# Last feed-forward turn taken by thirds of the tokens, its last four weight tiles loaded three times

### What does this kernel compute?

```python
def rms_norm(x, g):
    xf = x.astype(jnp.float32)
    y = xf * lax.rsqrt(jnp.mean(xf * xf, axis=-1, keepdims=True) + RMS_EPS)
    return (y * g.astype(jnp.float32)).astype(x.dtype)

def swiglu(h, w_gu, w_dn):              # D_MODEL 1024, D_FF 2816
    gu = h @ w_gu
    return (jax.nn.silu(gu[..., :D_FF]) * gu[..., D_FF:]) @ w_dn

def layer(x, ...):
    ...
    f = swiglu(rms_norm(x, ng[NORM_FFN_PRE]), w_gu, w_dn)
    x = x + rms_norm(f, ng[NORM_FFN_POST])
    return x, ...
```

### What was edited?

The last turn's first block goes through gate and up as before. Its second block goes by thirds: gate, up and both down products of one third, then the next third. The four weight tiles (gate and up of the second block, the two down tiles) are loaded, split and lowered anew for each third: 14 tiles in the last turn for 6. ScalarE, VectorE and GpSimd do the closing norm of finished thirds between the steps of the next. The squares lie in another place, the first third's mean uses bank 6, and in the second layer's opening the first products come ahead of the statistics of the third third and of the second.

```diff
...
-    SQF = tflat[:, 0:DB * CW].rearrange("p (b t) -> p b t", b=DB)
+    def squares_of_third(c):
+
+        return MIX[:, 0:DB * T].rearrange("p (b t) -> p b t", b=DB)[:, :, chunk(c)]
+
     F_RMS = [SIDE[:, T + 2 + c % 2 * CW:T + 2 + (c % 2 + 1) * CW] for c in range(CH)]
     X_RMS = [SIDE[:, T + 2 + 2 * CW:T + 2 + 3 * CW], tflat[:, DB * CW:(DB + 1) * CW], SIDE[:, T + 2 + 2 * CW:T + 2 + 3 * CW]]
-    X_BANK, F_BANKS = 6, (5, 7, 7)
+    X_BANK, F_BANKS = 6, (6, 7, 7)
     DOWN_BANKS = [6, 7, 0, 1, 2, 3, 4, 5]
...
-            with e.Fori(1, FB // 2) as i:
+            with e.Fori(1, FB // 2 - 1) as i:
                 for f in range(2):
                     gate_up_weights(i * 2 + f)
                 down_weights(i * 2)
+            gate_up_weights(FB - 2)
+            for c in range(CH):
+                gate_up_weights(FB - 1)
+                down_weights(FB - 2)
...
+                SQF = squares_of_third(c)
...
         for l in range(DEPTH):
-            if l == 0:
-                opening(0, 0)
-                x_stat(1)
-            else:
-                x_stat(1)
-                opening(0, 0)
+            opening(0, 0)
+            if l > 0:
+                f_stat(2)
+            x_stat(1)
...
+            def down_third(c):
+
+                for k in range(2):
+                    e.wait_ge(S(f"w_ready{k}"), 1)
+                    e.sem_inc(S(f"w_ready{k}"), -1)
+                    if k == 1:
+                        e.wait_ge(S("g_ready"), 1)
+                        e.sem_inc(S("g_ready"), -1)
+                    for m in range(DB):
                         b = DOWN_BANKS[m]
                         if k == 0:
                             claim(b)
@@ -1556,10 +1581,8 @@
                                            start=(k == 0 and w is WH and g is GH), stop=(k == 1 and g is GL))
                         if k == 1:
                             ins.then_inc(S("down_psum"), 1)
-                        elif m == DB - 1 and c == CH - 1:
+                        elif m == DB - 1:
                             ins.then_inc(S("w0_used"), 1)
-                        if by_block and i == 3:
-                            f_stat(0)

...
-            for f in range(2):
-                gate_up()
-            down(last=True)
+            gate_up()
+            for c in range(CH):
+                if c == CH - 1:
+                    f_stat(0)
+                dense8(0, 0, "gate_psum", chunks=(c,))
+                dense8(1, 3, "up_psum", chunks=(c,))
+                down_third(c)
             f_stat(1)
             if l < DEPTH - 1:
                 x_stat(0)
-            f_stat(2)
+            else:
+                f_stat(2)
...
+            def gains_out(c, *halves):
+                for h in halves:
+                    for b in range(4 * h, 4 * h + 4):
+                        at = G_AT + FFN_POST * DB + b
+                        ins = e.activation(R2[:, b, chunk(c)], R2[:, b, chunk(c)], ACT.Copy, scale=PRM[:, at:at + 1])
+                if 1 in halves:
+                    ins.then_inc(S("gained"), 1)
+
+            def used(s):
                 e.wait_ge(S(f"w{s}_used"), 1)
                 e.sem_inc(S(f"w{s}_used"), -1)
-                if l < DEPTH - 1:
-                    split(s)
+
+            def inner_high(c):
+                e.wait_ge(S("gu_ready"), 1)
+                e.sem_inc(S("gu_ready"), -1)
+                copy(GH[:, 1, chunk(c)], TMP[:, 1, chunk(c)]).then_inc(S("gh_ready"), 1)

...
             half(0)
-            half(1)
+            for c in range(CH):
+                if c == 1:
+                    f_squares(0)
+                elif c == 2:
+                    roots_ahead()
+                    root(F_RMS[0], F_BANKS[0])
+                silu(c)
+                split(0)
+                inner_high(c)
+                used(1)
+                split(1)
+                if c == 1:
+                    gains_out(0, 0)
+                if c < CH - 1:
+                    used(0)
+                    split(0)
+                    if c == 1:
+                        gains_out(0, 1)
+                    used(1)
+                    split(1)
+            f_squares(1)
+            used(0)
+            if l < DEPTH - 1:
+                split(0)
+            gains_out(1, 0, 1)
+            new_squares(0)
+            used(1)
+            if l < DEPTH - 1:
+                split(1)
             roots_ahead()
-            f_squares(0)
-            gains_out(0)
-            f_squares(1)
-            root(F_RMS[0], F_BANKS[0])
-            gains_out(1)
             root(F_RMS[1], F_BANKS[1])
-            new_squares(0)
             f_squares(2)
-            down_split(0)
-            down_split(1)
             if l < DEPTH - 1:
                 root(X_RMS[0], X_BANK)
-                new_squares(1)
                 x_high(0, 0, 1, 2, 3)
-            gains_out(2)
+            gains_out(2, 0, 1)
+            new_squares(1)
             root(F_RMS[2], F_BANKS[2])
...
-            def inner(c):
+            def inner(c, over=CH - 1):
                 e.wait_ge(S("silu_ready"), 1)
                 e.sem_inc(S("silu_ready"), -1)
                 e.wait_ge(S("up_psum"), 1)
                 e.sem_inc(S("up_psum"), -1)
-                if c == CH - 1:
-
+                if c == over:
                     give(e, "w1_used")
...
-                    if (c, m) == (CH - 1, DB - 1):
+                    if m == DB - 1:
...
             half(0)
-            half(1)
-            down_sums(0, *range(DB))
-            third_done()
-            down_sums(1, *range(DB))
-            third_done()
-            down_sums(2, *range(4))
-            out_normed(0, 0)
-            down_sums(2, 4, 5)
-            out_normed(0, 1)
-            down_sums(2, 6, 7)
-            third_done()
+            for c in range(CH):
+                if c == CH - 1:
+                    out_normed(0, 0)
+                lo(0)
+                inner(c, c)
+                inner_low(1, c)
+                lo(1)
+                if c == CH - 1:
+                    out_normed(0, 1)
+                if c < CH - 1 or l < DEPTH - 1:
+                    lo(0)
+                down_sums(c, *range(DB))
+                third_done()
+                if c < CH - 1 or l < DEPTH - 1:
+                    lo(1)
             out_normed(1, 0, 1)
             if l < DEPTH - 1:
                 NEXT = PRMS[:, (l + 1) * PRM_COLS:(l + 2) * PRM_COLS]
-                lo(0)
-                lo(1)
                 x_normed(NEXT, 0, 0, 1, 2, 3)
...
```

More of the change, by code:

```diff
@@ L1538, in gate_up, with down @@
                 dense8(1, 3, "up_psum")
-            def down(last=False):
+            def down():
                 for c in range(CH):
@@ L1544, in down @@
                     e.sem_inc(S("g_ready"), -1)
[L1545 to L1550, removed]
+                    for k in range(2):
+                        for m in range(DB):
+                            if c == 0 and m == 0:
+                                e.wait_ge(S(f"w_ready{k}"), 1)
+                                e.sem_inc(S(f"w_ready{k}"), -1)
+                            b = DOWN_BANKS[m]
+                            if k == 0:
+                                claim(b)
+                            for w, g in ((WH, GH), (WL, GH), (WH, GL)):
+                                ins = e.matmul(bank(b, 0, CW), w[:, k, m * P:(m + 1) * P], g[:, k, chunk(c)],
+                                               start=(k == 0 and w is WH and g is GH), stop=(k == 1 and g is GL))
+                            if k == 1:
+                                ins.then_inc(S("down_psum"), 1)
+                            elif m == DB - 1 and c == CH - 1:
+                                ins.then_inc(S("w0_used"), 1)
+            def down_third(c):
+                for k in range(2):
+                    e.wait_ge(S(f"w_ready{k}"), 1)
+                    e.sem_inc(S(f"w_ready{k}"), -1)
+                    if k == 1:
+                        e.wait_ge(S("g_ready"), 1)
+                        e.sem_inc(S("g_ready"), -1)
+                    for m in range(DB):
                         b = DOWN_BANKS[m]
@@ L2335, in f_squares @@
                 e.sem_inc(S("fsq_free"), -1)
-                settled(e.activation(SQF, R2[:, :, chunk(c)], ACT.Square))
+                settled(e.activation(squares_of_third(c), R2[:, :, chunk(c)], ACT.Square))
                 give(e, "fsq_ready")
[L2339 to L2345, removed]
+            def gains_out(c, *halves):
[6 more added lines that the diff above has]
+            def used(s):
                 e.wait_ge(S(f"w{s}_used"), 1)
                 e.sem_inc(S(f"w{s}_used"), -1)
-                if l < DEPTH - 1:
-                    split(s)
+            def inner_high(c):
+                e.wait_ge(S("gu_ready"), 1)
+                e.sem_inc(S("gu_ready"), -1)
+                copy(GH[:, 1, chunk(c)], TMP[:, 1, chunk(c)]).then_inc(S("gh_ready"), 1)
             def new_squares(c):
```

### What did one profiled run look like?

One profiled execution on the slowest core, in us unless ns is written; L12 is line 12 of the kernel. 1 busy time (PEld: TensorE's weight loads), 2 busy tenths in 40 slices (PEclk: granted clock), 3 DMA queues, 4 the chain that ended last, 5 costly groups with the idle time before them and its releaser, 6 DMA issues. The chain is left out here.

```text
span 3899.1 us, 84157 instructions
## 1 busy us (share of the span) xinstructions
PE 3522.6 (90%) x32590; PEld 3256.5 (84%) x32590; DVE 1769.8 (45%) x2675; ACT 1297.6 (33%) x2505; POOL 201.8 (5%) x258
## 2 busy tenths in 40 slices
PE   6998799988979999999889988998789799999996
PEld 5988477777869999999879875777688699999995
DVE  3264465535563333433442645564355634333335
ACT  3344444333552111111333444442335411111113
POOL 0121000000000000000201210000100000000002
PEclk9999698989999999999989987999899899999998
DMA  2222300137621111111122322001475111111111
GB/s 89 74 88 93 95 22 27 75 112 247 218 76 44 43 46 46 45 46 43 48 70 65 94 98 73 27 27 75 156 252 184 55 49 48 44 43 48 48 43 56
DMA packets 244033, 305.28 MB, mean 78 GB/s; under 512 B 27769, under 2 KB 197233, under 8 KB 242833
## 3 DMA queue, kind: packets, MB, share of 16 engines
q1 hardware_dynamic: 224656, 229.93, 18.6%
q0 software_dynamic: 19072, 71.14, 5.0%
HBM read 228.91 MB, written 65.63 MB: 76 GB/s over the span
## 5 line engine op out<-in xcount | busy, mean ns | idle before, releaser
L816 PE MATMUL PS<-HH,WH 128*128 128x352 f32 (+2 forms) x3536 | 1170.2, 331 | 53.9 <-PEq L800 53.9
L816 PE MATMUL PS<-HH,WL 128*128 128x352 f32 (+2 forms) x3536 | 1147.3, 324 | 0.0
L816 PE MATMUL PS<-HL,WH 128*128 128x352 f32 (+2 forms) x3536 | 1145.9, 324 | 0.0
L816 PEld LDWEIGHTS PS<-HH,WH 128*128 128x128 f32 x3536 | 675.6, 191 | 70.9 <-issue 67.1
L816 PEld LDWEIGHTS PS<-HH,WL 128*128 128x128 f32 x3536 | 675.0, 191 | 2.1 <-issue 0.6
L816 PEld LDWEIGHTS PS<-HL,WH 128*128 128x128 f32 x3536 | 673.1, 190 | 0.0
L2392 DVE TENSOR_TENSOR WL<-WRAW,WH 128x1024 fp32r<-128x1024 f32 x192 | 235.2, 1225 | 661.5 <-DVEq L2391 661.4
L1585 ACT CAST WH<-WRAW 128x1024 fp32r<-128x1024 f32 x220 | 230.6, 1049 | 663.6 <-ACTq L1594 605.4
L1555 PE MATMUL PS<-GH,WH 128*128 128x352 f32 x1056 | 340.3, 322 | 0.0
L1555 PE MATMUL PS<-GH,WL 128*128 128x352 f32 x1056 | 339.7, 322 | 0.0
L1555 PE MATMUL PS<-GL,WH 128*128 128x352 f32 x1056 | 339.7, 322 | 0.0
(11 more groups left out here) (336 smaller groups left out, 4932.2 us busy)
## 6 DMA issues: line engine op xcount, KB each, us to landing
WRAW<-in_w_gate_up SPq DMA_DIRECT2D x88, 512.0 KB, 3.8
W<-split_dram SPq DMA_DIRECT2D x48, 512.0 KB, 4.5
WRAW<-in_w_down SPq DMA_DIRECT2D x44, 512.0 KB, 3.4
WH<-split_dram SPq DMA_DIRECT2D x40, 512.0 KB, 3.8
WL<-split_dram SPq DMA_DIRECT2D x40, 512.0 KB, 4.6
WRAW<-in_w_in SPq DMA_DIRECT2D x38, 512.0 KB, 3.8
split_dram<-WH POOLq DMA_DIRECT2D x28, 512.0 KB, 5.3
split_dram<-WL POOLq DMA_DIRECT2D x28, 512.0 KB, 6.0
```

The costliest lines, as they stand in the source:

```text
L816: ins = e.matmul(out, lhs(k, wp), rhs(k, xp), start=first, stop=(k == n - 1 and xp == 1))
```

### What were the times without the change?

| what | us |
|---|---|
| median of 3 runs | 3893.13 |
| lowest, highest run | 3891.42, 3903.47 |
| the profiled execution's own time | 3900.95 |
| its span in the profile | 3899.1 |
| TensorE matmul busy, share of the span | 3522.6, 90% |
| TensorE weight load busy | 3256.5, 84% |
| VectorE busy | 1769.8, 45% |
| ScalarE busy | 1297.6, 33% |
| GpSimd busy | 201.8, 5% |

### What did the forecast say?

The prediction took TensorE to bound the kernel in the feed-forward part. It summed 3893 + 16 us of waits - 3 us between layers to about 3906 us, expected between 3892 and 3922.

### What happened to the run time?

The edit hardly moved the run time (+0.43%).

The changed kernel took 3910.75 us (median of 9 runs, 3903.52 to 3925.77), the kernel before 3894.56 us (9 runs, 3887.17 to 3903.47): a ratio of 1.0043, with a 95% interval of 1.0030 to 1.0057, which is 16.7 us more, between 11.7 and 22.2. The profiled execution took 3909.05 us, with a span of 3907.2 us.

A forecast was written before the change was run, and what follows sets the result against it.

The forecast's parts named there:

- a 3.8 us product cannot hide its tile: Last turn: one third's product lasts 3.8 us; split and low part, 1.05 and 1.23 us, queue with silu and norm.
- Where the waits stand: Last turn's waits: 1.4 us in the first third, 3.3 in the second, 3.3 in the third; 16 in all.
- The second layer's end keeps its length: Second layer's tail: third third's squares still wait for the second's root, 10 us behind the last product; length unchanged.
- 3 us back at the change of layers: Between the layers: 24 opening products, 3.7 us, move into a TensorE wait, giving 3 us less.

### Why the prediction came out near, and where two of its steps missed

The prediction was 3906 us against 3893 before: 16 us of new waits, 8 in each layer, less 3 us between the layers. Measured were 3910.75 us, a ratio of 1.0043 (1.0030 to 1.0057), 16.7 us more.

**The main cause** is the tiles made ready three times. With the four tiles loaded, split and lowered once per layer and everything else left as changed, the kernel took 0.9977 of the time before (0.9963 to 0.9992) where the changed one took 1.0043, some 26 us less. Its later thirds multiply by the wrong tiles, so it is no kernel to use; it shows that the order by thirds without its tiles would be slightly faster than before. The last turn's thirds, from the split behind the last whole-width up product to the last down product, take 53.6 and 53.7 us with three loads and 47.2 and 47.2 with one: 13.0 us in the two layers. Behind them one load gives back 3.5 us at the change of layers and 1.0 us at the end. That is 17.5 us by the traces; the rest of the 26 us shows in no touched stretch and stays open.

**That a 3.8 us product cannot hide its tile**: right. No wait was due to the loading from memory in the place looked at: the gate tile of the second third was issued at 1879.82, took about 3.8 us, and its split at 1884.19 came only when the first down product, over at 1883.98, had freed the slot; the up tile behind it, issued at 1884.45, was split at 1889.03, when the product over at 1888.66 had freed its own. It is the chain on ScalarE and VectorE that is late, and three loads for one cost 6.5 us per layer in the thirds. The smaller part of that is norm work in the way: with the closing norm moved behind all thirds, 53.6 us became 50.4, which without the 0.6 us of the mean that moved along is 2.7 us. The larger part, 3.8 us, is the tile chain by itself. The norm work stalls nothing alone, since with one load the same norm work made no product wait.

**Where the waits stand**: right in place and nearly right as a cost, but the sum took all of it as new. The prediction gave 1.4, 3.3 and 3.3 us to the three thirds. The first layer shows idle times of 0.58, 2.69 (0.35 + 1.69 + 0.65) and 2.29 us (0.62 + 1.37 + 0.30). Each wait costs 0.24 us besides (worked out in the last section), which makes 0.8, 3.4 and 3.0, so 7.2 us against the 8. The long wait of the second third has two parts. Silu began 4.89 us behind the start of the gate product, with the square ahead of it; with the norm moved away it was 4.26, so the square cost 0.6 us. The low part took 2.22 us for 1.23 beside GpSimd, 1.0 us more. The long wait of the third is the second table load, 1.28 us. The term was mis-sized: 16 us stood for both layers, and the thirds grew by 6.1 and 5.8. The main reason is that the old last turn had a wait too, ahead of the first third's mean, of 1.3 us in the first layer and 1.7 in the second, which the sum left out.

This low part started at 1895.91, while a GpSimd pass ran until 1897.06, and ended 1.07 us after that pass. The Trainium skill, "SBUF — State Buffer", section "Who interferes with whom", says that a VectorE instruction with two SBUF inputs contends with a GpSimd instruction that reads SBUF; this trace agrees, 2.22 us for 1.23.

**The second layer's end keeps its length**: nearly right. 37.3 us for 38.5; the third third's square started 7.9 us behind the last product where 10 had been forecast, still held by the second third's root.

**3 us back at the change of layers**, from moving the next layer's first products into an idle stretch: this step failed. It took 78.4 us for 77.7. The first products of the next layer did start earlier, 27.2 us behind the last down product against 30.2 us, but the reordering put the second third's squares (2.6 us) ahead of the third third's root on ScalarE and the early products ahead of its mean on TensorE (0.7 us of waiting). The early products ran from 1953.46 to 1959.6, 6.1 us for 24 instead of 3.8, on an engine idle for 12.8 us before. With the old order put back in the changed kernel this stretch took 74.9 us, 2.8 us less than before the change: so about 3 us were to be had, and the new order ate them. The threefold loading holds this stretch too: with one load and the new order it took 74.8 us, as VectorE had the third third's sums done 6.3 us behind the last down product for 8.6. Whether the two gains add was not tried.

So a term too large and one that failed to come partly cancelled, and the nearness of 3906 us is in part luck. The touched stretches grew by 6.1 + 0.7 + 5.8 - 1.2, 11.3 us unrounded, in the pair of traces, just under the measured 11.7 to 22.2. The rest is open. The stretch ahead of the first layer's thirds, in which no code differs, lay between 1871.7 and 1885.1 us over five profiles of five kernels, so one pair of traces cannot place 5 us. Whether the second layer's untouched part is systematically longer after the change (1806.6 before, 1808.2 to 1811.6 in the four profiles since) was not tried.

### What carries over to other kernels?

Cutting a product into thirds divides the time that hides its tile by three, while split and low part stay as long as they are: compare the tile's whole chain, with all that queues on those engines, with one product's time, here 3.8 us. When the last part's own chain (sums, squares, mean, root) sets the end, finishing earlier parts sooner buys little. And when work is moved up into an idle stretch, look at what it now stands ahead of, on every engine.

### What did the runs show of the hardware?

A return to silu after a root cost one table load, 1.28 us, and silu began at once behind it (1914.12 for 1912.83 + 1.28). The load began 4.26 us behind the start of its gate product (1912.83 - 1908.57), as far as silu itself began behind its own in the run with the closing norm moved behind all thirds, where it needed no load (1905.78 - 1901.52). So it waited for silu's input and lay fully on the path, although ScalarE had idled 1.50 us before. The Trainium skill, "ScalarE: Activation LUTs", section "What ACT_TABLE_LOAD costs", gives about 1283 ns for the load and about 1380 ns of drain besides. The load agrees; between load and silu this trace shows no such time (0.01 us), and the measurement decides.

After 12.8 us of idle time TensorE's matmuls stood 0.29 us apart at a granted clock of 0.50, the lower of its levels (1.2 GHz), and 0.16 us apart once it was back at 1.00 (2.4 GHz). In the thirds, where it waited seven times for 0.3 to 1.7 us, the granted clock was 1.00 throughout: these waits cost no clock.

A wait between two products costs more than the idle time printed with it. In steady flow a matmul starts 0.16 us before the one ahead of it ends, and the first one after a wait runs 0.40 us for 0.32. With 0.24 us for each, the six waits that went with the single load, 4.98 us as printed, come to 6.4 us, and the stretch shrank by 6.45.
